# History rows and sample rows projected side by side as 144 columns in the first four units

## The chip, the cores and the metric

One Trainium2 chip, all 8 cores, each running the same program on its own share of the data. The metric is the device time in microseconds of the slowest core.

## What is computed

One inference step of a streaming encoder layer over 2 new streams of 16384 frames and 32 running streams of 32 frames. Weights are shared. Cut to what matters:

```python
hn = rmsnorm(h, g_mix);  proj = hn @ w_in           # 1024 -> 3072
hA, bA, cA, zA, vB, zB = split(proj)                # six sections of 512
u  = cA * hA                                        # mixer A: causal conv of width 3, with history
yA = bA * (uu[0:T]*w0 + uu[1:1+T]*w1 + uu[2:2+T]*w2 + conv_b) * silu(zA)
# mixer B: per group g the trailing mean over 2/4/8/16 frames minus the frame, a 128x128 map, a scale
yB = (pooled @ pool_w[g]) * pool_scale * silu(zB)
h  = h + concat(yA, yB) @ w_out
h  = h + (p @ w_ple) * sigmoid(rmsnorm(h, g_ple) @ w_gate)
return rmsnorm(h, g_final), last 2 rows of u, last 15 rows of vB
```

## The kernel before

Each core takes 4096 frames of one new stream, 16 history rows ahead of them (HALO, whose projections give the first u and v history), and 4 running streams (128 rows, block S0 = 4). The frames are 32 blocks of 128 rows, 512 frames a step. A block is normalised (square1 on ScalarE, stat1 on VectorE, pow1 on GpSimd, scale1), transposed on TensorE or later by a DMA, and copied to hnT. Work runs in units n: step n // 4, channel group c = n % 4. A unit has six projections of 8 matmuls with 512 columns: A0 and A1 (h, C), A2 and A3 (z, B), then two of mixer B (v, z), written here B0 and B1. From unit 4 on each unit also runs the output projection (wout, two times 8 matmuls) of block n - 4, and from unit 5 on gate and ple of block n - 5.

Each engine's program is an order written out by hand, with semaphores. TensorE's results lie in seven PSUM banks taken in turn (use_bank), so a bank waits until the reader of the use seven places back is done; transposes share one more bank (TR), so each waits for the copy of the one before.

Weights come as float32 stages of 512 KB through nine staging views (six stages "in" per unit: 0 to 3 are winA, 4 and 5 are winB), and VectorE or ScalarE converts them (convert_in). In the first four units TensorE waits for the conversions of the unit. A stage's view is free for the next stage when it is converted, and SyncE issues its loads in order, so a late conversion holds all loads behind it: gate 0 waits for stage 5 of unit 3. w_out is loaded as eight DMAs by GpSimd, which convert to bf16 on the way, in unit 2 behind mix_a(2); wout(0) waits for all eight.

In units 0 to 3 the history rows (hnTh) have matmuls of their own with 16 columns (proj with HALO: two sections behind A1, one ahead of B0). The sample block (hnTS) has its projections, section by section with 128 columns (proj_s), after unit 3, between the transposes of blocks 5 to 8 that unit 4 needs, and mixer code of its own (u_copy_s, conv0_s, taps_s, pooled_s, mix_a_s and others) behind that.

```python
if n == 3:
    n_transposes(5); proj_s(0); proj_s(1); n_transposes(6); pool_mm(3)
    for sec in (2, 3, 4): proj_s(sec)
    n_transposes(7); n_transposes(8); proj_s(5)
```

## Time and profile before

| | us |
|---|---|
| median of 2 runs | 663.86 (663.75 to 663.96) |
| the profiled execution | 663.73 |
| its span, slowest core (core 6) | 662.0 |
| spans of the eight cores | 660.5, 659.8, 661.0, 660.9, 660.2, 660.1, 662.0, 659.3 |
| mean granted clock of the eight cores | 0.996, 0.996, 0.996, 0.991, 0.995, 0.996, 0.993, 0.996 |

The span runs from the first to the last instruction of a core. Busy matmuls overlap, since each is longer than the distance between two, so costs are read from starts in the timeline and from the chain, not from busy times. Times below are of core 6, counted from its first instruction. In the code, line 426 is the projection's matmul, 438 that of unit 0's first four, 445 a transpose, 483 the sample's, 508 the output projection's, 469 pooling.

### The profile page before, as it was taken

Reading aid. Unit: us, or ns where it says so; the run is one execution under the profiler, and the core shown is the slowest. Engines: PE = TensorE matmul, PEld = TensorE weight load, DVE = VectorE, ACT = ScalarE, POOL = GpSimd, SP = SyncE. Lnnn points to the kernel's source line nnn. Section 1 sums busy time; section 2 is a strip of 40 time slices with the busy share of each in tenths; the row PEclk is TensorE's granted clock in tenths of the full one; section 3 lists DMA queues with packets and bytes.
Section 4 is the critical chain, followed back from the end, with each engine's and each line's share of the span. In section 5 each row is a group of like instructions: output and inputs, shape, how many; then the busy total and the mean of one; then the engine's idle time right before and its main releaser. Section 6 shows DMA issues by size and latency. Waiting matters only on the chain.

```text
span 662.0 us, 10938 instructions; the slowest of 8 cores (659.3 to 662.0 us)
## 1 busy us (share of the span) xinstructions
PE 622.6 (94%) x3148; PEld 294.7 (45%) x3208; DVE 339.6 (51%) x584; ACT 345.3 (52%) x574; POOL 267.1 (40%) x319
## 2 busy tenths in 40 slices
PE   1879989999999999999999999999999999999992
PEld 1434754444444444444444444444444444444441
DVE  3377668454544544444444544454445444455554
ACT  4466744555555545555555555555555344444552
POOL 2145345533455325433554336423653336422442
PEclk9999989999999999999999999999999999999998
DMA  8994998824453455433353445453333223232122
GB/s 246 313 329 164 228 263 247 233 70 116 116 135 114 127 128 160 128 112 92 100 159 90 119 127 160 127 128 115 83 110 92 59 70 89 80 111 66 65 95 95
DMA packets 73128, 90.42 MB, mean 137 GB/s; under 512 B 52704, under 2 KB 53728, under 8 KB 73072
## 3 DMA queue, kind: packets, MB, share of 16 engines
q1 hardware_dynamic: 22288, 75.31, 34.1%
q10 hardware_dynamic: 49632, 12.33, 11.4%
q0 software_dynamic: 1152, 2.10, 2.1%
q8 instruction: 27, 0.44, 0.3%
q14 instruction: 29, 0.24, 0.1%
HBM read 62.02 MB, written 17.48 MB: 120 GB/s over the span
## 4 chain that ended last, share of the span: by engine, by line
PE 89%; issue 3%; DVE 2%; DMA 2%; POOL 1%; ACT 1%; DVEq 0%; SPq 0%; POOLq 0%; ACTq 0%
PE PB L426 47%; PE PB L508 17%; PE PB L515 17%; PE PB L523 4%; PE PB L438 1%; PE TR L445 1%; DMA xn<-xp 1%; PE PB L469 1%; PE PB L483 1%; DMA hbT<-hb 1%; DVE hnT L878 0%; POOL xo L1297 0%; POOL sB L1253 0%; POOL sA L1253 0%; POOL st L1213 0%
## 5 line engine op out<-in xcount | busy, mean ns | idle before, releaser
L426 PE MATMUL PB<-hnT,winA 128*128 128x512 bf16 x973 | 223.0, 379 | 4.2 <-ACT winA L763 3.1
L1213 POOL TENSOR_TENSOR st<-st,nh 128x1 f32<-128x1 f32 x99 | 57.0, 575 | 253.7 <-DVE st L861 120.0
L426 PEld LDWEIGHTS PB<-hnT,winA 128*128 128x128 bf16 x992 | 96.5, 98 | 119.3 <-issue 4.6
L515 PE MATMUL PB<-wgb,hbT 128*128 128x512 bf16 x516 | 118.5, 379 | 3.2 <-DVE hbT L885 1.8
L508 PE MATMUL PB<-woutb,yT 128*128 128x512 bf16 x499 | 114.1, 379 | 1.7 <-DVE yT L992 1.2
L426 PE MATMUL PB<-hnT,winB 128*128 128x512 bf16 x502 | 115.0, 379 | 0.7
L1297 POOL TENSOR_TENSOR xo<-xo,th 128x1024 f32<-128x1024 f32 x32 | 75.3, 2353 | 27.4 <-DVE th L899 27.4
L515 PEld LDWEIGHTS PB<-wgb,hbT 128*128 128x128 bf16 x528 | 51.4, 98 | 65.4 <-issue 4.0
L892 DVE TENSOR_TENSOR xo<-PB,xo 128x512 f32<-128x512 f32 x66 | 45.6, 691 | 64.2 <-PE PB L508 61.1
L508 PEld LDWEIGHTS PB<-woutb,yT 128*128 128x128 bf16 x512 | 50.0, 98 | 61.6 <-issue 1.4
L426 PEld LDWEIGHTS PB<-hnT,winB 128*128 128x128 bf16 x512 | 49.8, 98 | 59.3
L643 ACT ACTIVATE hb<-xo 128x512 bf16<-128x512 f32 x66 | 41.0, 627 | 47.8 <-DVE xo L892 47.8
L694 ACT ACTIVATE th<-PB,st 128x512 f32<-128x512 f32 x66 | 44.7, 685 | 34.9 <-PE PB L515 23.7
L682 ACT ACTIVATE th<-xo 128x1024 f32<-128x1024 f32 x32 | 33.8, 1057 | 49.4 <-POOL xo L1297 49.4
L922 DVE SCALAR_TENSOR_TENSOR xo<-xo,st,gfin_sb 128x1024 f32<-128x1024 f32 x32 | 45.8, 1432 | 25.8 <-POOL st L1213 25.8
L710 ACT ACTIVATE tA<-UP,prm_sb 128x512 f32<-128x512 f32 x32 | 26.0, 813 | 62.3 <-DVE UP L936 62.3
L1241 POOL TENSOR_TENSOR yT<-tA 128x512 bf16<-128x512 f32 x32 | 41.3, 1290 | 24.5 <-DVE tA L951 23.4
L899 DVE SCALAR_TENSOR_TENSOR th<-th,PB 128x512 f32<-128x512 f32 x64 | 41.2, 683 | 17.1 <-PE PB L523 15.3
L951 DVE TENSOR_TENSOR tA<-PB,tA 128x512 f32<-128x512 f32 x32 | 22.1, 690 | 53.2 <-PE PB L426 53.1
L936 DVE TENSOR_TENSOR UP<-PB,UP 128x512 f32<-128x512 f32 x32 | 22.1, 692 | 52.9 <-PE PB L426 52.9
L722 ACT ACTIVATE VP<-PB 128x512 f32<-128x512 f32 x32 | 19.0, 595 | 42.0 <-issue 34.0
L634 ACT ACTIVATE hn<-xn,st 128x1024 bf16<-128x1024 f32 x29 | 33.1, 1142 | 6.2 <-POOL st L1213 6.2
(127 smaller groups left out, 588.7 us busy)
## 6 DMA issues: line engine op xcount, KB each, us to landing
xn<-xp SPq DMA_DIRECT2D x32, 512.0 KB, 6.3
xo<-xp SPq DMA_DIRECT2D x32, 512.0 KB, 3.9
yp<-xo SPq DMA_DIRECT2D x31, 512.0 KB, 3.1
xo<-w_in SPq DMA_DIRECT2D x9, 512.0 KB, 10.3
pin<-ppT SPq DMA_DIRECT2D x8, 512.0 KB, 5.9
yT<-w_in SPq DMA_DIRECT2D x6, 512.0 KB, 10.2
woutb<-w_out POOLq DMA_DIRECT2D x8, 256.0 KB, 18.4
th<-w_in SPq DMA_DIRECT2D x3, 512.0 KB, 11.4
```

The source lines that it names most:

```text
L426: mm = e.matmul(dst[:, 0:n], lhsT=wts[:, c, k, r * 128:(r + 1) * 128], rhs=src[:, k, 0:n], start=(k == 0), stop=(k == 7))
L508: mm = e.matmul(b[:, :], lhsT=yT_of(i)[:, k, j * 128:(j + 1) * 128], rhs=woutb[:, k, hf * 512:(hf + 1) * 512], start=(k == 0), stop=(k == 7))
L515: mm = e.matmul(b[:, :], lhsT=hbT[:, k, :], rhs=wgb[:, k, hf * 512:(hf + 1) * 512], start=(k == 0), stop=(k == 7))
L643: e.activation(out=hb[:, hf * 512:(hf + 1) * 512], in_=xo[:, q % NXO, hf * 512:(hf + 1) * 512], func=AF.Copy).then_inc(a_hb, 1)
L682: e.activation(out=th[:, :], in_=xo[:, q % NXO, :], func=AF.Square, accum_out=st3[:, q:q + 1]).then_inc(a_sq3, 1)
L694: e.activation(out=th[:, hf * 512:(hf + 1) * 512], in_=bank("G", q, hf)[:, :], func=AF.Tanh, scale=st2[:, q:q + 1]).then_inc(a_th, 1)
L892: e.tensor_tensor(out=x, in0=bank("W", q, hf)[:, :], in1=x, op=ALU.add).then_inc(v_add, 1)
L899: e.scalar_tensor_tensor(out=t, in0=t, scalar=1.0, in1=bank("P", q, hf)[:, :], op0=ALU.add, op1=ALU.mult).then_inc(v_gp, 1)
L922: e.scalar_tensor_tensor(out=x, in0=x, scalar=st3[:, q:q + 1], in1=gfin[:], op0=ALU.mult, op1=ALU.mult).then_inc(v_fin, 1)
L1213: e.tensor_tensor(out=col, in0=col, in1=nh[:, :], op=ALU.pow).then_inc(done, 1)
L1241: e.tensor_tensor(out=yT_of(i)[:, c, :], in0=tA3[:, :], in1=tA2[:, :], op=ALU.mult).then_inc(g_ya, 1)
L1297: e.tensor_tensor(out=x, in0=x, in1=th[:, :], op=ALU.add).then_inc(g_add, 1)
```

## The change

The normalised history rows and the sample rows lie side by side in one tile of 144 columns (hnTX). proj_s(n) runs once in each of units 0 to 3 and projects both with the unit's channel group: six sections of 8 matmuls with 144 columns, in two banks (h, C, B; then z, v, z). In units 1 to 3 it stands between A1 and A2, in unit 0 behind B1. The 16-column matmuls are gone, and so is the sample part after unit 3. The sample's mixer work is cut into four parts, one a unit, with scratch in wgb and hbT; the history products now come out of the same banks. The loads of blocks 4 and 8 stand earlier in SyncE's queue, blocks 5 to 8 are normalised and transposed in units 2 and 3, and conversions of gate weights are spread over unit 3 and unit 4. The core of the diff:

```diff
@@ -76,8 +76,10 @@
         hn = [sb(f"hn{i}", [128, D], BF16) for i in range(2)]
         hb = sb("hb", [128, D], BF16)
         hnT = [sb(f"hnT{i}", [128, 8, 512], BF16) for i in range(2)]
-        hnTh = sb("hnTh", [128, 8, HALO], BF16)
-        hnTS = sb("hnTS", [128, 8, 128], BF16)
+
+        NS = HALO + 128
+        hnTX = sb("hnTX", [128, 8, NS], BF16)
+        hnTh, hnTS = hnTX[:, :, 0:HALO], hnTX[:, :, HALO:NS]
         yTS = sb("yTS", [128, 8, 128], BF16)
         yT = [sb(f"yT{i}", [128, 8, 512], BF16) for i in range(2)]
...
+        scr = wgb[:, 4:8, :].bitcast(F32).rearrange("p k n -> p (k n)")
+        tS3, tS2 = scr[:, 0:512], scr[:, 512:1024]
+        uh = scr[:, 1024:1168]
+        sa1, sb1, sa0 = [scr[:, o:o + 4 * t].rearrange("p (s t) -> p s t", s=4)
+                         for o, t in ((1168, 34), (1304, 32), (1432, 32))]
+        tB3s = wgb[:, 7, 512:1024]
+        tS1 = hbT[:, :, :].bitcast(F32).rearrange("p k n -> p (k n)")
...
+                    if k == 5:
+                        e.wait_ge(a_hhn, 1)
+                        take_tr("halo", 0)
+                        transposes(hn[0], 0, 8, HALO).then_inc(pe_th, 1)
...
+            def proj_s(n):
+
+                c = n % 4
+                secs = [(winA, 0), (winA, 1), (winA, 3), (winA, 2), (winB, 0), (winB, 1)]
+                for half in range(2):
+                    b = take("S", n, half)
+                    for o, (wts, r) in enumerate(secs[3 * half:3 * half + 3]):
+                        for k in range(8):
+                            mm = e.matmul(b[:, o * NS:(o + 1) * NS], lhsT=wts[:, c, k, r * 128:(r + 1) * 128],
+                                          rhs=hnTX[:, k, :], start=(k == 0), stop=(k == 7))
+                    mm.then_inc(pe_s, 1)
...
-                        e.wait_ge(a_hhn, 1)
-                        take_tr("halo", 0)
-                        transposes(hn[0], 0, 8, HALO).then_inc(pe_th, 1)
...
-                    if n < 4:
-                        e.wait_ge(v_hT, 1)
-                        for r in range(2):
-                            proj(take("hA", n, r), winA, c, r, hnTh, HALO, pe_hA)
...
-                if 5 <= n <= NU:
+                if 4 <= n <= NU:
                     pool_mm(n - 1)
+                if n == 4:
+                    pool_mm_s()
+                if 1 <= n < 4:
+                    wait_converted(e, ("in", c, 4))
+                    wait_converted(e, ("in", c, 5))
+                    proj_s(n)
                 if 1 <= n < NU:
                     for r in (2, 3):
                         proj(take("A", n, r), winA, c, r, src, 512, pe_a)
+                if n == 3:
+                    n_transposes(6)
+                if n == 0:
+                    wait_converted(e, ("in", c, 4))
+                    wait_converted(e, ("in", c, 5))
+                    proj(take("B", n, 0), winB, c, 0, src, 512, pe_b)
+                    n_transposes(S0)
+                    proj(take("B", n, 1), winB, c, 1, src, 512, pe_b)
+                    e.wait_ge(v_hT, 1)
+                    e.wait_ge(v_nT, S0 + 1)
+                    proj_s(n)
                 if 1 <= n < 4:
                     pool_mm(n - 1)
-                if n < NU:
+                if n == 2:
+                    n_transposes(5)
+                if n == 3:
+                    n_transposes(7)
+                if 0 < n < NU:
                     if n in w_at:
                         wout(w_at[n])
-                    if n < 4:
-                        wait_converted(e, ("in", c, 4))
-                        wait_converted(e, ("in", c, 5))
-                        proj(take("hB", n), winB, c, 0, hnTh, HALO, pe_hB)
-                    if n == 4:
-                        pool_mm_s()
                     proj(take("B", n, 0), winB, c, 0, src, 512, pe_b)
+                    if n == 3:
+                        n_transposes(8)
                     proj(take("B", n, 1), winB, c, 1, src, 512, pe_b)
                 if n <= NU and n in w_at and not o_by_dma(w_at[n]):
                     o_transposes(w_at[n])
...
-                    n_transposes(5)
-                    proj_s(0)
-                    proj_s(1)
-                    n_transposes(6)
-                    pool_mm(3)
-                    for sec in (2, 3, 4):
-                        proj_s(sec)
-                    n_transposes(7)
-                    n_transposes(8)
-                    proj_s(5)
...
+                if n < 4:
+                    e.wait_ge(v_hu, n + 1)
...
+            square1(S0)
+            u_copy(0)
+            silu_a(0)
+            scale1(S0)
+            convert_in(("in", 1, 2))
+            v_copy(0)
+            silu_b(0)
+            convert_in(("in", 1, 3))
             for n in range(4):
-                u_copy(n)
+                if n == 3:
+                    square1(6)
                 if n >= 1:
-                    e.wait_ge(v_hu, n)
-                e.wait_ge(pe_hA, 2 * n + 1)
-                e.activation(out=t16h[:, 0:HALO], in_=bank("hA", n, 0)[:, 0:HALO], func=AF.Copy).then_inc(a_hh, 1)
-                conv0(n)
-                if n == 1:
-                    square1(S0)
-                if n == 3:
-                    square1(5)
-                silu_a(n)
-                if n < 3:
-                    convert_in(("in", n + 1, 2))
-                    convert_in(("in", n + 1, 3))
-                if n == 1:
-                    scale1(S0)
-                if n == 3:
-                    scale1(5)
-                    square1(6)
-                e.wait_ge(pe_hB, n + 1)
-                e.activation(out=VP[gof(n)][:, 0, 0:16], in_=bank("hB", n)[:, 0:HALO], func=AF.Copy).then_inc(a_hv, 1)
-                v_copy(n)
+                    u_copy(n)
                 if n == 3:
                     scale1(6)
-                silu_b(n)
+                    square1(7)
+                if n in (1, 2):
+                    convert_in(("in", n + 1, 2))
+                u_copy_s(n)
+                conv0(n)
+                conv0_s(n)
+                silu_a_s(n)
+                v_copy_s(n)
+                silu_b_s(n)
+                if n == 2:
+                    square1(5)
+                if n >= 1:
+                    silu_a(n)
+                if n in (1, 2):
+                    convert_in(("in", n + 1, 3))
+                if n == 2:
+                    scale1(5)
+                if n == 3:
+                    scale1(7)
+                    square1(8)
+                    scale1(8)
+                if n >= 1:
+                    v_copy(n)
+                    silu_b(n)
                 if n < 3:
                     convert_in(("in", n + 1, 5))
-            u_copy_s()
-            square1(7)
-            for c in range(4):
-                conv0_s(c)
-            scale1(7)
-            silu_a_s()
-            square1(8)
-            v_copy_s()
-            scale1(8)
             square1(9)
...
+            def u_mul_s(c):
+                e.wait_ge(a_su, c + 1)
+                e.tensor_tensor(out=USA[:, 4 * c:4 * c + 4, 2:34], in0=streams(bank("S", c, 0)[:, NS + HALO:2 * NS]),
+                                in1=streams(uh[:, HALO:NS]), op=ALU.mult).then_inc(v_su, 1)
...
+            def pooled_s(n):
+
+                g = gof(n)
+                V = VSA[:, 4 * g:4 * g + 4, :]
+                e.wait_ge(a_sv, n + 1)
+                if g >= 2:
+                    e.wait_ge(g_ss, 4 if g == 3 else 7)
+                    fin = sums_s(g)[1][:, :, 16:48]
+                elif g == 1:
+                    e.tensor_tensor(out=sa1, in0=V[:, :, 14:48], in1=V[:, :, 13:47], op=ALU.add).then_inc(v_ss, 1)
+                    e.wait_ge(v_ss, 1)
+                    e.tensor_tensor(out=sb1, in0=sa1[:, :, 2:34], in1=sa1[:, :, 0:32], op=ALU.add).then_inc(v_ss, 1)
+                    e.wait_ge(v_ss, 2)
+                    fin = sb1
+                else:
+                    e.tensor_tensor(out=sa0, in0=V[:, :, 16:48], in1=V[:, :, 15:47], op=ALU.add).then_inc(v_ss, 1)
+                    e.wait_ge(v_ss, 3)
+                    fin = sa0
...
+                if k == 4:
+                    e.wait_ge(g_sya, 4)
+                    e.wait_ge(pe_sm, 1)
                 convert(("gate", k), wgb[:, k, :], prm[:, 8 + k:9 + k])
 
+            e.wait_ge(pe_th, 1)
+            e.tensor_copy(out=hnTh, in_=TR[:, :].rearrange("p (k t) -> p k t", k=8)[:, :, 0:HALO]).then_inc(v_hT, 1)
             for n in range(4):
                 if n == 0:
-                    e.wait_ge(pe_th, 1)
-                    e.tensor_copy(out=hnTh[:], in_=TR[:, :].rearrange(
-                        "p (k t) -> p k t", k=8)[:, :, 0:HALO]).then_inc(v_hT, 1)
-                else:
-                    pooled(n - 1)
-                halo_u(n)
+                    stat1(S0)
+                if n == 3:
+                    stat1(6)
                 u_mul(n)
-                if n in tr_at:
-                    copy_hnT(tr_at[n])
                 if n < 3:
                     convert_in(("in", n + 1, 0))
+                if n == 0:
+                    convert_in(("in", n + 1, 1))
+                    copy_hnT(S0)
+                halo_u(n)
+                u_mul_s(n)
+                if n in (1, 2):
+                    convert_in(("in", n + 1, 1))
+                if n == 3:
+                    stat1(7)
                 taps(n)
-                if n == 1:
-                    stat1(S0)
-                if n == 3:
+                taps_s(n)
+                b_mul_s(n)
+                if n == 2:
                     stat1(5)
                 if n >= 1:
+                    pooled(n - 1)
+                    if gof(n - 1) >= 2:
+                        pooled_s(n - 1)
+                if n == 3:
+                    stat1(8)
+                    copy_hnT(6)
+                b_mul(n)
+                if n >= 1:
                     mix_b(n - 1)
+                if n == 2:
+                    copy_hnT(5)
+                if n == 3:
+                    copy_hnT(7)
                 if n < 3:
-                    convert_in(("in", n + 1, 1))
-                b_mul(n)
+                    convert_in(("in", n + 1, 4))
                 if n == 3:
-                    stat1(6)
+                    convert_gate(0)
                 if gof(n) < 2:
                     window_sum(n)
-                if n < 3:
-                    convert_in(("in", n + 1, 4))
-            copy_hnT(5)
+                    pooled_s(n)
+                if n == 3:
+                    copy_hnT(8)
             pooled(3)
-            copy_hnT(6)
-            stat1(7)
-            u_mul_s()
-            for c in range(4):
-                taps_s(c)
-            mix_b(3)
-            b_mul_s()
-            stat1(8)
-            for k in (0, 1):
-                convert_gate(k)
-            copy_hnT(7)
-            copy_hnT(8)
             stat1(9)
-            for k in (2, 3):
-                convert_gate(k)
+            convert_gate(1)
...
-                if n == 4:
-                    pooled_s()
-                else:
+                if n > 4:
...
-                    for k in (4, 5):
+                    for k in (2, 3, 4, 5):
...
+            pow1(S0)
...
+                if n == 2:
+                    pow1(5)
+                if n == 3:
+                    pow1(6)
+                    pow1(7)
                 if n >= 1:
                     v_hist(n - 1)
-                if n == 1:
-                    pow1(S0)
                 if n == 3:
-                    pow1(5)
+                    pow1(8)
                 mix_a(n)
-                if n == 3:
-                    pow1(6)
+                mix_a_s(n)
                 if n == 2:
 
                     e.wait_ge(a_sq1, 4)
@@ -1328,11 +1341,8 @@
                         e.dma_start(out=woutb[:, k, :], in_=w_out[k * 128:(k + 1) * 128, :]).then_inc(d_wo, 16)
                 if gof(n) >= 2:
                     window_sum(n)
+                    sums_of_sample(n)
             v_hist(3)
-            for q in (7, 8):
-                pow1(q)
-            mix_a_s()
-            sums_of_sample()
...
+            load_xn(4)
             load_in(1, 0, 6)
-            load_xn(4)
             load_in(2, 0, 6)
             load_xn(5)
             load_in(3, 0, 4)
             load_xn(6)
             load_in(3, 4, 6)
             load_xn(7)
+            load_xn(8)
             load_stage(("gate", 0))
-            load_xn(8)
             load_stage(("gate", 1))
             load_xn(9)
             load_stage(("gate", 2))
```

## Rows read from the trace of the kernel before

**Rows 1.** The page, share of the chain that ended last, by engine

```profile
PE 89%; issue 3%; DVE 2%; DMA 2%; POOL 1%; ACT 1%; DVEq 0%; SPq 0%; POOLq 0%; ACTq 0%
```

**Rows 2.** The comparison of cores: span, mean granted TensorE clock

```profile
core 3: 660.9 us, clock 0.991
...
core 6: 662.0 us, clock 0.993
```

**Rows 3.** TensorE's waits, 0 to 110 us: us in total, times, longest

```profile
PE PB L426 <- ACT winA L763: 3.1, 2, 1.7
...
PE TR L445 <- ACT hn L634: 2.5, 1, 2.5
...
PE PB L469 <- DVE tB L982: 0.8, 1, 0.8
```

**Rows 4.** Timeline of TensorE: start us, duration, line, count

```profile
29.00 0.35 PE L445 MATMUL TR<-idb,hn 16*128 16x16 bf16 x8
...
53.15 0.55 PE L426 MATMUL PB<-hnTh,winA 128*128 128x16 bf16 x16
...
53.55 0.61 PE L445 MATMUL TR<-idb,hn 128*128 128x128 bf16 x8
...
86.67 1.01 PE L445 MATMUL TR<-idb,hn 128*128 128x128 bf16 x8 [2.53 <-ACT hn L634]
...
90.59 3.40 PE L426 MATMUL PB<-hnT,winA 128*128 128x512 bf16 x15
...
97.73 2.32 PE L508 MATMUL PB<-woutb,yT 128*128 128x512 bf16 x10
```

**Rows 5.** The chain in order of time: start us, us, line, count

```profile
54.16 3.45 PE PB L426 x16
...
57.61 0.22 PE PB L469
...
72.93 0.45 PE TR L445 x8
...
73.38 3.57 PE PB L483 x64
```

**Rows 6.** Groups of ScalarE by form, 28 to 91 us: busy us, mean ns

```profile
L710 ACT ACTIVATE tA<-UP,prm_sb 128x512 f32<-128x512 f32 x4 | 3.3, 814 | 10.3 <-DVE UP L936 10.3
...
L702 ACT ACTIVATE UP<-PB 128x512 f32<-128x512 f32 x4 | 2.4, 589 | 4.0 <-PE PB L438 4.0
...
L788 ACT ACTIVATE t16h<-PB 128x16 f32<-128x16 f32 x4 | 0.7, 183 | 3.6 <-PE PB L426 3.6
```

**Rows 7.** Timeline of VectorE, conversions, taps and b_mul(2)

```profile
35.83 2.98 DVE L1057 TENSOR_SCALAR winB<-th,prm_sb 128x256 bf16<-128x256 f32 x4
...
45.59 0.75 DVE L942 SCALAR_TENSOR_TENSOR tA<-UP,prm_sb,tA 128x512 f32<-128x512 f32 x1 [0.23 <-ACT tA L710]
...
61.04 0.68 DVE L951 TENSOR_TENSOR tA<-PB,tA 128x512 f32<-128x512 f32 x1
...
63.93 1.13 DVE L1057 TENSOR_SCALAR winB<-xo,prm_sb 128x256 bf16<-128x256 f32 x4
...
80.00 0.35 DVE L1011 SCALAR_TENSOR_TENSOR tA<-pT,prm_sb,tA 128x128 f32<-128x128 f32 x1
```

**Rows 8.** W_out's DMAs by line: issue ns, first and last start; to landing

```profile
L1328 POOL DMA_DIRECT2D woutb<-w_out x8: 533/565/737, 64.7 to 68.6; - x8
...
DMA to landing us min/median/max: 10.5/18.4/28.7
```

**Rows 9.** Busy time in two stretches; last columns clock, DMA share, GB/s

```profile
58.00:66.00 8.00, 7.82 (x50) 3.64 (x50) 7.69 (x16) 6.01 (x14) 3.48 (x5) 1.00 0.02 9
...
66.00:98.00 32.00, 28.75 (x304) 21.00 (x305) 18.97 (x46) 19.89 (x33) 13.99 (x25) 0.95 1.04 242
```

**Rows 10.** Timeline of SyncE's queue, issue of gate 0

```profile
63.84 0.33 SPq L1426 DMA_DIRECT2D xo<-w_gate  x1
```

**Rows 11.** The stretches again, 85 to 90 us, granted clock third from last

```profile
85.00:90.00 5.00, 3.33 (x34) 3.35 (x35) 2.96 (x6) 2.19 (x3) 4.43 (x8) 0.66 1.08 238
```

More of the change, by code:

```diff
@@ L469, in pool_mm @@
                 e.matmul(b[:, :], lhsT=pwb[:, gof(n), :], rhs=tB3[:, :], start=True, stop=True).then_inc(pe_m, 1)
-            def proj_s(sec):
-                b = take("S", sec)
-                if sec == 0:
-                    e.wait_ge(v_nT, S0 + 1)
-                for c in range(4):
-                    o = c if sec < 4 else gof(c)
-                    for k in range(8):
-                        if sec < 4:
-                            w = winA[:, c, k, sec * 128:(sec + 1) * 128]
-                        else:
-                            w = winB[:, c, k, (sec - 4) * 128:(sec - 3) * 128]
-                        mm = e.matmul(b[:, o * 128:(o + 1) * 128], lhsT=w, rhs=hnTS[:, k, :],
-                                      start=(k == 0), stop=(k == 7))
-                mm.then_inc(pe_s, 1)
+            def proj_s(n):
[8 more added lines that the diff above has]
+                    mm.then_inc(pe_s, 1)
             def pool_mm_s():
@@ L745, in silu_a_s @@
[L745 to L757 removed]
+                return ap.rearrange("p (s t) -> p s t", s=4)
@@ new lines, in v_copy_s, with silu_b_s @@
+            def v_copy_s(n):
+                g = gof(n)
+                e.wait_ge(pe_s, 2 * n + 2)
+                e.activation(out=VP[g][:, 0, 0:16], in_=bank("S", n, 1)[:, NS:NS + HALO], func=AF.Copy).then_inc(a_hv, 1)
+                e.activation(out=VSA[:, 4 * g:4 * g + 4, 16:48], in_=streams(bank("S", n, 1)[:, NS + HALO:2 * NS]),
+                             func=AF.Copy).then_inc(a_sv, 1)
+            def silu_b_s(n):
+                g = gof(n)
+                e.wait_ge(pe_s, 2 * n + 2)
+                e.activation(out=tS1[:, g * 128:(g + 1) * 128], in_=bank("S", n, 1)[:, 2 * NS + HALO:3 * NS],
+                             func=AF.Silu).then_inc(a_szb, 1)
```

194 lines of the change are left out of this document (75 added, 119 removed).

## The prediction, made before the changed kernel was run

> **What bounds the kernel now.** I read the page first: TensorE makes up 89% of the chain of work that ended last [rows 1]. The kernel is a stream of matmuls, and a change is worth what it takes out of that stream or out of its gaps. The profiled execution lasts 663.73 us, 1.73 us more than its span of 662.0 us, and stands 0.13 us under the median of 663.86 us. The comparison of cores comes next: core 6 is the slowest, and with core 3 it has the lowest mean clock [rows 2].
>
> The waits of TensorE then say where the gaps are. The three largest are 3.1 us for converted input weights (two waits), 2.5 us for the normalised rows of block 8, 0.8 us for unit 0's pooled rows [rows 3]. They lie ahead of 90 us. From 97.73 us on, where block 0's output projection starts [rows 4], what the stream does is the same before and after. So I ask when that projection will start. It needs the work of the early units done, their mixer results, and all eight pieces of w_out.
>
> **What the matmuls cost.** Sixteen of 512 columns take 3.45 us, 0.216 each. Sixty-four of 128 columns take 3.57 us, 0.056 each. Eight transposes take 0.45, a pooling matmul 0.22 [rows 5]. The line between the first two is 0.42 ns a column, so one of 144 columns costs 0.0625 us. A unit's first two projections of history rows, 16 matmuls of 16 columns, take 53.55 - 53.15 = 0.40 us [rows 4], 0.025 each.
>
> Removed: 96 matmuls of 16 columns, 2.4 us, and 192 of 128 columns, 10.7 us. Added: 192 of 144 columns, 12.0 us, as 3.0 us in each of four units. Net 1.1 us less. The Trainium skill's page "TensorE: Matmul & The Clock Gate", section "Back-to-back issue gap", says that in a real stream of weight loads and matmuls one of 128 columns comes every 81 ns or so. By it the 192 would cost 15.6 us or more, at least 3.6 us above my sum. The row above is such a stream and shows 56 ns: the trace disagrees, and I keep the row.
>
> **Where the stream will stand.** I lay the new order out with those prices, on core 6, and write A, B for pairs of projections (3.45 us each).
>
> Unit 0. The first projections and the history transposes end at 29.35 as now [rows 4]. The sample block's load is moved ahead of unit 1's weights, so its normalised rows should be ready at about 31.1, when B's first half is done. Then 0.45 for transposes, B's second half, 3.0 for the sample: the stream is at 36.4. This covers the first wait for unit 1's weights, 1.7 us [rows 3].
>
> Unit 1. A0 and A1: 39.85. Now the stream needs winB of unit 1, half of which VectorE converts, and VectorE is late. Its order in unit 0 becomes a chain that begins when half the sample matmuls are through (34.9): ScalarE's copy of 144 columns, 0.28 by the line between 16 and 512 columns, the history product, ScalarE's first tap 0.81 [rows 6], two taps of 0.75, two sample taps of 0.35 [rows 7], two products of 0.3 and 0.7, and only then the conversion. With 0.1 us at each handover it starts at 39.95. It took 2.98 us where GpSimd's product ran beside it and 1.13 us where none did [rows 7]; here mix_a(0) runs beside it, so I take 2.98. The stream stands from 39.85 to 42.95: a new wait of 3.1 us (1.3 at the low price).
>
> Then sample 3.0, A 3.45, 0.5 of waiting because pooled(0) has slipped behind the sample taps, 0.22, B 3.45: unit 2 starts at 53.6. A, sample, A, 9.9 us: 63.6. A wait of 0.7 for pooled(1), 0.22, 1.0 for the normalised block 5, 0.45, B: unit 3 starts at 69.35. A, sample, A: 79.25. Then 0.45 for transposes, 1.3 of waiting for pooled(2), 0.22, 1.1 because the single transpose bank is handed over late, 0.45, half of B, 0.45, the other half, 0.6 for the last copy. Unit 4 starts at 87.3; now it starts at 90.59 [rows 4], so it gains 3.3 us. With 6.9 us for its A projections, 0.45 for block 9 and 0.44 for two pooling matmuls, the stream would reach the output projection at 95.1, against 97.73.
>
> **What waits there.** GpSimd issues w_out's eight pieces behind mix_a(2), the first at 64.7. The last is issued at 68.6 and lands 28.7 us later, at 97.3 [rows 8], only 0.4 us before it is used. It shows as no wait, but it has no slack. Now b_mul(2), which mix_a(2) needs, ends at 61.7 [rows 7], after A3 of unit 2 at 57.6 [rows 5]. In the new order A3 ends at 63.6 and b_mul(2), behind pooled(1) and pooled_s(1), at 65.1: 3.4 us later. The sample's product mix_a_s(2) adds 0.4. The first piece goes at 68.5.
>
> How long the pieces take is the unknown. From first issue to last landing it is 32.6 us now, so the late end is 101.1. But the DMA engines stand idle from 58 to 66 us and are full from 66 to 98 [rows 9]. In the new order the first gate block waits for the last winB half, which ScalarE converts at about 71.7; its issue goes from 63.84 [rows 10] to 71.8. Block 8's load, now beside it, goes into the idle time. So w_out is alone for 3.3 us. If two busy queues share the engines by halves, those 3.3 us save as much again: early end 97.8, and 97.3 if the issue is not held by the longer form of GpSimd's product. I take 98.3, nearer the early end. The Trainium skill's page "DMA: Bandwidth & Descriptors" says of arbitration that each engine takes turns between the queues that have work. By that rule the early end is right and the result some 1 us lower. No row of before shows w_out alone.
>
> **The sum.** Output projection at 98.3 instead of 97.73: +0.6. The sample's pooling matmul no longer lies between it and B: -0.2. Together +0.4.
>
> The clock. On core 6 the stream stood for 2.5 us before 86.67, and the eight transposes then took 1.01 us where those of block 4 at 53.55 took 0.61 [rows 4]. The granted clock from 85 to 90 us was 0.66 of full [rows 11], so part of it at the lower level of 1.2 GHz: 5 x 0.34 = 1.7 us at most. Of eight cores, core 3 and core 6 show a mean clock under 0.995: 0.991 and 0.993 [rows 2]. The change has two gaps of this kind on each core, 3.1 us at 40, which also delays w_out, and 3.2 us before the output projection. The time is that of the slowest of eight cores, so I add 1.2 us, a good part of one fall. Forecast: 663.73 + 0.4 + 1.2 = 665.3 us.
>
> **Rivals.**
> 1. Forecast: w_out takes the place of the waits. 665.3, from 663.6 (early end, no fall) to 667.5 (both falls). Chance 0.5.
> 2. w_out comes early, because it has the engines to itself at first and then meets less traffic. The output projection starts at 95.1 to 96.5: 663.73 - 2.8 = 660.9 to 662.3. For it: the idle engines before 66. Against it: an issue 3.8 us later, and gate blocks beside it from 72. Chance 0.2.
> 3. Slower, by one mechanism: w_out drains no faster than now, the software queue being slow by itself. It lands at 101.1, +3.4 - 0.2, with the same term for the clock 668.1. It decides once the drain is over 31 us. Chance 0.18.
> 4. The change doesn't do what it says: ScalarE and VectorE, each with some 2 us more in every early unit, hold the stream so that unit 4 starts no earlier than 90.6. For it: the wait at winB and the four that follow it. Then the stream saves only what lies behind 90.6, 0.2 us less 0.2 for a third pooling matmul, and pays the clock: 663.7 to 666. Chance 0.1.
> The last 0.02 are for neither.
>
> **Range and chances.** 661.5 to 668.5 leaves out the best of case 2 and the worst of case 3. 2% of this kernel is 13.3 us, about what its measurement can tell from no change. The three largest waits make 6.4 us and the work removed 1.1; no sum of cases reaches 13.3 on either side. Faster 0.01, same 0.97, slower 0.02.
>
> **What would show it.** Right: TensorE's waits at line 426 for winA gone, a wait of 2 to 3 us before unit 1's sample matmuls on VectorE's winB; w_out's first issue near 68.5; unit 4 started at 86 to 89; a wait at line 508 that ends at 97 to 101. Wrong: unit 4 after 90, sample matmuls over 70 ns each, w_out issued before 66 or landed before 95, or a wait for gate blocks ahead of the first gate projection.

## The result, and the profile after

The changed kernel takes 668.76 us (median), the kernel before 663.60 in the same comparison. The ratio is 1.0072, 95% interval 1.006 to 1.0085: 4.8 us slower by the ratio and 5.2 by the medians, within the 2% of "same". Two of the twelve executions of the changed kernel fell in a slower state of the chip (691 and 792 us); the ratios here and below leave such executions out, and without them this median is 668.3. That is 3.0 us above the forecast of 665.3 and just under the upper end of its range, 668.5; the median of all twelve lies 0.3 us beyond it.

| | before | after |
|---|---|---|
| profiled execution, us | 663.73 | 667.68 |
| span of its slowest core | 662.0 (core 6) | 666.0 (core 1) |
| output projection starts on that core | 97.73 | 102.94 |
| from there to the end of the span | 564.3 | 563.1 |
| unit 4 starts, slowest core / all cores | 90.59 / 87.5 to 90.6 | 92.57 / 89.5 to 92.7 |

On all eight cores the output projection now starts at 98.3 to 102.9, where it was 95.6 to 97.7. What lies behind it takes 562.8 to 563.6 us. So the loss arises ahead of 103 us. The comparison of cores:

```profile
core 1: 666.0 us, clock 0.993
core 2: 661.4 us, clock 0.994
```

The page, share of the chain that ended last by engine, against [rows 1]:

```profile
PE 88%; DMA 4%; DVE 2%; issue 2%; ACT 2%; POOL 1%; SPq 0%; DVEq 0%; POOLq 0%; ACTq 0%
```

The share of DMA has doubled; its rows are those of `xn`, below. TensorE's waits on core 1 up to 110 us, against [rows 3]:

```profile
PE PB L478 <- DVE tB L993: 5.1, 3, 2.5
...
PE PB L488 <- DVE winB L1063: 3.1, 1, 3.1
PE TR L454 <- ACT hn L637: 2.9, 2, 2.0
```

The 3.1 us for winA are gone. In their place stand 3.1 us for winB, and the pooled rows (line 478) cost 5.1 where they cost 0.8. The timeline of TensorE, core 1, against [rows 4]:

```profile
36.06 1.16 PE L488 MATMUL PB<-hnTX,winB 128*128 128x144 bf16 x16
37.06 3.62 PE L431 MATMUL PB<-hnT,winA 128*128 128x512 bf16 x16
43.76 2.16 PE L488 MATMUL PB<-hnTX,winA 128*128 128x144 bf16 x32 [3.08 <-DVE winB L1063]
...
52.89 0.58 PE L478 MATMUL PB<-tB,pwb 128*128 128x512 bf16 x1 [2.52 <-DVE tB L993]
53.27 5.05 PE L431 MATMUL PB<-hnT,winB 128*128 128x512 bf16 x16
58.16 3.62 PE L431 MATMUL PB<-hnT,winA 128*128 128x512 bf16 x16
...
86.53 0.38 PE L478 MATMUL PB<-tB,pwb 128*128 128x512 bf16 x1 [1.75 <-DVE tB L993]
...
92.57 3.61 PE L431 MATMUL PB<-hnT,winA 128*128 128x512 bf16 x16 [0.91 <-DVE hnT L890]
98.18 0.61 PE L454 MATMUL TR<-idb,hn 128*128 128x128 bf16 x8 [1.99 <-ACT hn L637]
...
102.94 3.61 PE L513 MATMUL PB<-woutb,yT 128*128 128x512 bf16 x16 [0.26 <-issue]
```

The B pair at 53.27 takes 4.89 us to the next start instead of 3.45. It stands behind a gap of 2.5 us, and its stretch has 0.68 of the granted clock (third from last column), so part of it ran at 1.2 GHz (the columns are those of [rows 11]: the stretch, busy times, then clock, DMA share and GB/s):

```profile
53.00:58.00 5.00, 5.00 (x17) 1.96 (x17) 2.79 (x6) 0.60 (x1) 2.44 (x4) 0.68 1.05 325
```

VectorE, core 1, shows why both gaps are there. It comes to winB only when it has done unit 0's mixer. GpSimd's product mix_a(0), from 41.2 to 42.4, runs beside that conversion, and GpSimd's window sums, from 43.1 to 48.0, beside the two conversions for winA that follow:

```profile
40.35 0.68 DVE L964 TENSOR_TENSOR tA<-PB,tA 128x512 f32<-128x512 f32 x1
40.95 2.36 DVE L1063 TENSOR_SCALAR winB<-th,prm_sb 128x256 bf16<-128x256 f32 x4
43.23 0.68 DVE L949 TENSOR_TENSOR UP<-PB,UP 128x512 f32<-128x512 f32 x1
43.83 1.88 DVE L1063 TENSOR_SCALAR winA<-pin,prm_sb 128x512 bf16<-128x512 f32 x2
...
46.29 2.03 DVE L1063 TENSOR_SCALAR winA<-xo,prm_sb 128x512 bf16<-128x512 f32 x2
48.24 0.98 DVE L955 SCALAR_TENSOR_TENSOR tA<-UP,prm_sb,tA 128x512 f32<-128x512 f32 x1
...
51.48 0.68 DVE L985 SCALAR_TENSOR_TENSOR tB<-sB,VP 128x512 bf16<-128x512 f32 x1
```

The last row is pooled(0), for which TensorE waits at 52.89. At the other end, the chain in order of time shows what block 9's transposes wait for. Its load stands behind gate 0 in SyncE's order, gate 0 waits for the last conversion of unit 3's winB by ScalarE, and the load then takes 16 us in full queues; in the kernel before it was issued at 71.6 and landed at 81.0.

```profile
75.03 1.19 ACT winB L772 x3
76.22 0.50 ACT winB L772
76.79 0.33 SPq L1436
...
77.83 16.15 DMA xn<-xp
94.17 1.16 ACT hn L632 x2
```

W_out, which the forecast put on the path, is not on it. Compare the issues and landings on core 1 with [rows 8]: the last issue at 75.5 and the slowest landing, 21.5 us, give 97.0 at the latest, and the projection at 102.94 waits 0.26 us for "issue" only.

```profile
L1341 POOL DMA_DIRECT2D woutb<-w_out x8: 533/562/782, 71.6 to 75.5; - x8
...
DMA to landing us min/median/max: 5.5/11.9/21.5
```

### The profile page after: what moved, and what is told of

Its sections match the earlier page's. It is cut to its first block, busy times and chain, and to the rows that moved or that the text cites. A ratio compares the mean times of both kernels' runs of the same rounds, so it can differ in the third digit from the quotient of the medians.

```text
span 666.0 us, 10864 instructions; the slowest of 8 cores (661.4 to 666.0 us)
## 1 busy us (share of the span) xinstructions
PE 624.8 (94%) x3112; PEld 292.3 (44%) x3112; DVE 341.8 (51%) x590; ACT 347.2 (52%) x582; POOL 267.3 (40%) x322
## 3 DMA queue, kind: packets, MB, share of 16 engines
q1 hardware_dynamic: 22288, 75.31, 33.6%
## 4 chain that ended last, share of the span: by engine, by line
PE 88%; DMA 4%; DVE 2%; issue 2%; ACT 2%; POOL 1%; SPq 0%; DVEq 0%; POOLq 0%; ACTq 0%
PE PB L431 45%; PE PB L513 17%; PE PB L520 17%; PE PB L528 4%; DMA xn<-xp 4%; PE PB L443 1%; PE TR L454 1%; PE PB L478 1%; PE PB L488 1%; ACT winB L772 0%; POOL st L1223 0%; DVE winB L1063 0%; POOL xo L1307 0%; ACT hn L637 0%; DVE hnT L890 0%
## 5 line engine op out<-in xcount | busy, mean ns | idle before, releaser
L431 PE MATMUL PB<-hnT,winB 128*128 128x512 bf16 x512 | 117.5, 382 | 0.0
L513 PE MATMUL PB<-woutb,yT 128*128 128x512 bf16 x512 | 115.7, 379 | 1.5 <-DVE yT L1003 1.2
L913 DVE SCALAR_TENSOR_TENSOR th<-th,PB 128x512 f32<-128x512 f32 x64 | 41.2, 683 | 18.3 <-PE PB L528 16.9
```

Of the source, the lines that this page charges most:

```text
L431: mm = e.matmul(dst[:, 0:n], lhsT=wts[:, c, k, r * 128:(r + 1) * 128], rhs=src[:, k, 0:n], start=(k == 0), stop=(k == 7))
L513: mm = e.matmul(b[:, :], lhsT=yT_of(i)[:, k, j * 128:(j + 1) * 128], rhs=woutb[:, k, hf * 512:(hf + 1) * 512], start=(k == 0), stop=(k == 7))
L913: e.scalar_tensor_tensor(out=t, in0=t, scalar=1.0, in1=bank("P", q, hf)[:, :], op0=ALU.add, op1=ALU.mult).then_inc(v_gp, 1)
```

## The experiments

Five theories for the 4.8 us: the two gaps in unit 1 come from winB's conversion alone (A); they cost by the clock (B); they come from the dependence that the shared matmul makes, since unit 0's mixer of 512 columns now waits for the sample block (C); the loss at the end is block 9's load and the traffic around it (D); or it is VectorE beside GpSimd (E). "After" below is the changed kernel, 1.0072; ratios are to the kernel before. 0.001 is 0.66 us.

**E1, theory A: convert winB early.**

```diff
                     copy_hnT(S0)
+                    convert_in(("in", n + 1, 4))
...
-                if n < 3:
+                if n in (1, 2):
                     convert_in(("in", n + 1, 4))
```

> Edit: VectorE converts its half of unit 1's winB right behind the copy of the sample's transposes, ahead of the history product and taps, where it stood idle for 3.2 us in the changed kernel. Theory A (the time is lost where TensorE waits in unit 1 for VectorE's conversion, 3.1 to 3.8 us on every core, and for the fall of the clock that follows): the wait goes from 3.1 us to under 1 us, its rest being the bank that b_mul(0) frees. Since pooled(0) is held by GpSimd's sums too, part comes back as a longer wait there (from 1.3 or 2.5 to about 2.5 us). Net 2 to 3 us less than the changed kernel, 665.5 to 666.5. Rival B (the loss is in the sum of many slipped steps and GpSimd's sums set unit 1's end): under 0.7 us less, 668.

Measured: 670.03 us, 1.0089 (1.0061 to 1.0116): no gain, where 2 to 3 us were expected. The wait before the second sample matmuls fell from 3.1 to 0.6 us, but that for pooled(0) grew to 4.4, and the B pair behind it took 6.1 us. The timeline of TensorE, core 4:

```profile
41.05 2.16 PE L488 MATMUL PB<-hnTX,winA 128*128 128x144 bf16 x32 [0.60 <-DVE tA L964]
...
52.06 0.59 PE L478 MATMUL PB<-tB,pwb 128*128 128x512 bf16 x1 [4.39 <-DVE tB L993]
52.44 6.29 PE L431 MATMUL PB<-hnT,winB 128*128 128x512 bf16 x16
```

VectorE, the same core:

```profile
35.32 1.14 DVE L1063 TENSOR_SCALAR winB<-th,prm_sb 128x256 bf16<-128x256 f32 x4 [2.25 <-DMA th<-w_in]
...
40.23 0.68 DVE L964 TENSOR_TENSOR tA<-PB,tA 128x512 f32<-128x512 f32 x1
...
45.75 1.54 DVE L955 SCALAR_TENSOR_TENSOR tA<-UP,prm_sb,tA 128x512 f32<-128x512 f32 x1
47.39 1.57 DVE L958 SCALAR_TENSOR_TENSOR tA<-UP,prm_sb,tA 128x512 f32<-128x512 f32 x1
```

The conversion took 1.14 us where GpSimd was idle, against 2.36. But the window sums still ran from 43.3 to 48.4, and now unit 1's taps lay beside them, at 1.54 and 1.57 instead of 0.75. Theory A falls: pooled(0) let TensorE go on at 52.06 instead of 52.89, since b_mul(0), on which GpSimd's queue depends, stayed at 40.2. The clock took back the rest, which makes theory B a part of the answer. The pooling matmul and the B pair behind the longer gap took 5.2 to 6.5 us on all eight cores, where 3.7 is the undisturbed time, and on six cores it fell once more in unit 3: their mean clock is 0.989 to 0.991, against 0.993 to 0.994 on the cores of the changed kernel.

**E2, theory D: block 9's load ahead of the gate blocks.**

```diff
             load_xn(8)
+            load_xn(9)
             load_stage(("gate", 0))
             load_stage(("gate", 1))
-            load_xn(9)
```

> Edit: the load of block 9 is issued ahead of gates 0 and 1 in SyncE's queue, so that it no longer waits behind gate 0 for the last winB stage of unit 3. Theory: in the changed kernel block 9's rows land so late (issued at 77.8, landed at 94.0 on the slowest core) that its transposes hold unit 4 by 0.3 to 2.0 us, by core. With the edit the load is issued near 70 and landed before 85, the wait at block 9's transposes is gone, and the slowest core gains 1 to 2 us: about 667. Rival: the time is set by what follows (w_out or the bank hand-over), and the wait moves to the output projection unchanged: 668.8.

Measured: 667.73 us, 1.0055 (1.0035 to 1.0076). The wait for block 9 is gone (at most 0.2 us on any core), and the slowest core's output projection starts at 101.58. But a wait of 1.16 us has come behind it, since the last gate stage landed late. The chain in order of time, core 1:

```profile
83.27 24.96 DMA pin<-w_gate
...
109.00 0.17 DVE yTS L1055
```

TensorE's timeline, the same core:

```profile
110.26 3.61 PE L431 MATMUL PB<-hnT,winA 128*128 128x512 bf16 x16 [1.16 <-DVE yTS L1055]
```

The gain is some 1 us, and the two intervals overlap, so it is not certain; part of the wait only moved to the next load in the same full queues.

**E3, theory B: fill the gap.** One projection of unit 1 is computed twice, 1.73 us of work in the place of idle time; nothing else changes.

```diff
+                        b = take("A", n, 1)
+                        if n == 1:
+                            for k in range(8):
+                                e.matmul(b[:, 0:512], lhsT=winA[:, c, k, 128:256], rhs=src[:, k, 0:512], ...)
-                        proj(take("A", n, 1), winA, c, 1, src, 512, pe_a)
+                        proj(b, winA, c, 1, src, 512, pe_a)
```

> Edit: in unit 1 the C projection's eight matmuls of 512 columns run twice, the first time for nothing, which adds 1.73 us of work in the 3.1 us gap before the sample matmuls. The output is unchanged. If the fall of the clock after that gap (granted clock 0.59 to 0.77 of full for 4 us on most cores, or on some after the next gap) costs the 1.2 to 1.5 us that I put down for it, TensorE with more work is faster: the gap is 1.4 us, no fall follows there, and the time is 0.5 to 1.5 us under the changed kernel's, 667.3 to 668.3. If the fall is hidden by the later wait for pooled(0), the time is the same within 0.3 us, and the wait for pooled(0) grows by what the clock gives back.

Measured: 670.05 us, 1.0083 (1.0065 to 1.01). The wait for winB fell from 3.1 to 1.3, but on core 7 that for pooled(0) was 2.7 and B behind it took 4.8 us, 52.81 to 57.58: the low clock stood behind the second gap as before. On five other cores unit 1 had no fall, but unit 3 had: from the pooling matmul to unit 4 it took 7.6 to 7.7 us instead of 6.0. So the fall moved and did not go away. The 1.7 us of added work filled idle time; the 0.7 us by which the ratios differ is inside the intervals. How much the clock costs in all this run can't say, since the second gap stayed.

**E4: pooled rows ahead of the sample's taps on VectorE.**

```diff
                 taps(n)
-                taps_s(n)
-                b_mul_s(n)
                 if n == 2:
                     stat1(5)
                 if n >= 1:
                     pooled(n - 1)
+                taps_s(n)
+                b_mul_s(n)
```

> Edit: in each early unit VectorE computes the pooled rows of the unit before ahead of the sample's taps and product, not behind them. Theory: the waits for pooled rows (1.3 to 2.5 us in unit 1, 0.9 in unit 2, 1.75 in unit 3) come from 1.0 us of sample work put in front of them. Expected: the second and third wait shrink by 0.9 each, the first only as far as GpSimd's sums allow; b_mul ends at the same time. In sum 1 to 2 us less, about 667. Rival: GpSimd's sums or what follows in VectorE's queue set them, and the time stays at 668.8.

Measured: 666.88 us, 1.0041 (1.0025 to 1.0056), 2 us better than after. The three waits of line 478 fell from 5.1 to 2.5 us. On core 2, whose waits are shown, 1.4 us came back as a wait for the transpose bank (0.2 before this edit) and 2.6 as the wait for block 9 (up to 2.0 before it). TensorE's waits, core 2:

```profile
PE TR L454 <- ACT hn L637: 4.1, 3, 2.6
PE PB L488 <- DVE winB L1063: 3.1, 1, 3.1
PE PB L478 <- DVE tB L993: 2.5, 3, 1.6
PE TR L454 <- DVE hnT L890: 1.4, 1, 1.4
```

**E5, theory E: E4, and GpSimd's window sums of unit 0 ahead of its product.** They need only v, which is there early.

```diff
+                if n == 0:
+                    window_sum(n)
                 mix_a(n)
                 mix_a_s(n)
```

> Edit: as e4 (pooled rows ahead of the sample's taps), and GpSimd computes unit 0's window sums ahead of its product mix_a(0) instead of behind it; it stood idle for 10 us before that product. Theory C (after the first runs): what ends unit 1 is pooled(0), which comes at 50 to 53 us in every kernel whatever is done to the gap before it (with winB converted early the gap only moved there, 4.4 us), and it is late because GpSimd's sums start behind mix_a(0), hence behind b_mul(0), hence behind half of the sample matmuls. Expected: sums done by 44 instead of 48, unit 1's pooling matmul at 49 to 49.8 instead of 50.9 in e4, 1 us less than e4: 665.5 to 666. Rival: VectorE's own queue (conversions and taps slowed beside GpSimd) sets it, and it stays at e4's 666.9.

Measured: 669.84 us, 1.0087 (1.0071 to 1.0103), 3 us worse than E4. The sums, 37.3 to 42.4 us on core 4, now lie beside unit 0's taps. VectorE's timeline:

```profile
37.42 1.47 DVE L958 SCALAR_TENSOR_TENSOR tA<-UP,prm_sb,tA 128x512 f32<-128x512 f32 x1
38.82 1.14 DVE L1018 SCALAR_TENSOR_TENSOR wgb<-pT,prm_sb,wgb 128x128 f32<-128x128 f32 x1
40.07 1.09 DVE L1021 SCALAR_TENSOR_TENSOR wgb<-pT,prm_sb,wgb 128x128 f32<-128x128 f32 x1
```

A tap of 0.75 took 1.47 and two of 0.35 took 1.14 and 1.09, so b_mul(0) came 2.2 us later and the wait for winB grew to 5.5 us (6.2 on core 6). Behind it the clock fell on every core: 48 matmuls of 144 columns took 4.7 to 5.9 us instead of 3.0. Theory E is a part: what GpSimd overlaps is paid on VectorE. Running it earlier changed which instruction paid, and hardly the sum. On core 4, what VectorE's instructions between 35 and 52 us took beyond their undisturbed times adds up to 3.9 us after the change, 3.9 in E1 and 4.1 here.

The Trainium skill, page "SBUF — State Buffer", section "Who interferes with whom", has a mechanism that fits: a VectorE instruction with two inputs in SBUF and a GpSimd instruction that reads SBUF use one port exclusively, and the later one blocks until the first is done. The trace agrees in size: a sum lasts 1.05 to 1.3 us, and none of the taps shown is longer by more than 0.82. B_mul(0), which reads one of its inputs from PSUM, kept its 0.68 beside a sum (41.47 in this run).

**E6, theory C: the history rows of unit 0 apart.** Unit 0's 24 matmuls of 16 columns stand again behind the first half of B; its sample matmuls have 128 columns; units 1 to 3 keep their 144. So conv0(0), the taps and b_mul(0) no longer wait for the sample block. Two moves come with it: VectorE converts winB right behind b_mul(0), and GpSimd's window sums of unit 0 stand right behind mix_a(0), both ahead of the sample's mixer work. The core of the edit:

```diff
                     proj(take("B", n, 0), winB, c, 0, src, 512, pe_b)
+                    proj_h()
                     n_transposes(S0)
...
-                                          rhs=hnTX[:, k, :], start=(k == 0), stop=(k == 7))
+                                          rhs=hnTX[:, k, lo:NS], start=(k == 0), stop=(k == 7))
```

> Edit, undoing one part of the change in unit 0 alone: the history rows have their own 24 matmuls of 16 columns again, behind B0, and the sample rows 48 of 128 columns; so the history product, convolution, b_mul(0), VectorE's winB conversion and GpSimd's sums no longer wait for the sample matmuls. Units 1 to 3 keep the 144 columns. Theory C: the cost of the change is the dependence that the shared matmul puts on unit 0's mixer, not the matmuls. b_mul(0) ends at 36 to 37 instead of 41, the wait at winB (3.1 us) is gone, unit 1's pooling matmul comes at 47 to 48.5 instead of 51.4 to 53.4, and no fall of the clock follows: 3.5 to 5 us less than the changed kernel, 663.5 to 665. Rival A (the placement between A's pairs costs it, since each unit's sample taps delay pooled rows): under 1.5 us less. Rival O: the output projection then waits for w_out or block 9 and gives most of it back.

Measured: 664.92 us, 1.0009 (0.9998 to 1.0021), 4.2 us better than after by the ratios. VectorE's timeline, core 3:

```profile
34.18 0.75 DVE L993 SCALAR_TENSOR_TENSOR tA<-UP,prm_sb,tA 128x512 f32<-128x512 f32 x1 [1.38 <-ACT tA L733]
...
35.97 0.69 DVE L1002 TENSOR_TENSOR tA<-PB,tA 128x512 f32<-128x512 f32 x1 [0.17 <-DVE tA L996]
36.57 2.98 DVE L1101 TENSOR_SCALAR winB<-th,prm_sb 128x256 bf16<-128x256 f32 x4
```

B_mul(0) comes at 35.97 instead of 40.35 (core 1 above). On this core the wait for pooled(0) fell to 0.66 us and that for winB to 2.54, now for ScalarE's half; on the eight cores they are at most 1.0 and 1.7 to 2.5. The expected end of the winB wait and of the falls of the clock did not come. The gain is the 3.5 to 5 us that theory C expected: most of the loss comes with one dependence in one unit. How much of it the two moves bring by themselves is not shown; with the dependence kept, early moves of the same work brought nothing (E1) or cost 3 us (E5).

**E7: E6, E4 and E2 together.**

> Edit: e6 and, with it, the two edits that gained by themselves, pooled rows ahead of the sample's taps (e4) and block 9's load ahead of the gate stages (e2). Theory C: they remove separate waits (unit 0's chain, slipped pooled rows in units 1 to 3, block 9) and nearly add up: 2 to 3 us less than e6, 661 to 662.5, at or under the kernel before (663.6 to 664.4). Rival: they hide each other, and it stands within 0.7 us of e6.

Measured: 663.31 us, 0.9985 (0.997 to 1.0). That is 1.6 us better than E6, less than the 2 to 3 expected: the gains of E4 and E2 add up in part. The output projection starts at 95.2 to 98.1. The wait of 1.25 us of E2's kind shows on three cores.

**E8, theory D again: w_out issued at the start of unit 2**, on the changed kernel.

> Edit on the changed kernel: GpSimd issues w_out's eight loads at the start of unit 2 instead of behind its products, so 7 to 9 us earlier (near 63 instead of 71.6), into the time when the DMA engines are idle. My forecast had w_out's landing as what the output projection waits for; by it this gains what it gives in time, 3 us and more. Rival, which the trace of the changed kernel speaks for (last piece landed at 93 to 97, the projection at 98 to 103 behind the wait for block 9's transposes): w_out itself is no wait any more, and the gain is at most what block 9's load gets from emptier queues, 0.5 to 1.5 us: 667.3 to 668.3.

Measured: 665.93 us, 1.0027 (1.0016 to 1.0038), 3.0 us better than after. Busy time in two stretches of the changed kernel, core 1; the last columns are clock, DMA share and GB/s:

```profile
60.00:70.00 10.00, 8.60 (x74) 5.25 (x71) 7.18 (x19) 8.13 (x18) 3.42 (x7) 1.00 0.01 3
70.00:85.00 15.00, 14.41 (x112) 8.61 (x112) 7.74 (x20) 10.13 (x23) 7.23 (x13) 1.00 0.73 119
```

And of this kernel, the same core:

```profile
60.00:70.00 10.00, 8.21 (x72) 5.02 (x70) 8.35 (x23) 5.95 (x13) 7.78 (x14) 1.00 0.86 111
70.00:85.00 15.00, 13.03 (x103) 7.75 (x101) 8.31 (x23) 11.22 (x24) 1.79 (x4) 1.00 1.04 250
```

The gain has the size that my forecast's reading gave, 3 us, but another mechanism: no core of the changed kernel waits for w_out. W_out was not late; its place in the queues was bad. Issued into the ten idle microseconds it is out of the way, the engines then move 250 GB/s where they moved 119, and what comes behind lands sooner: the loads of `xn`, 16.1 and 20.9 us on core 1 after the change, take 7.9 and 13.5 here. Block 9's wait is gone, and so is the one that E2 met later.

**E9 and E10: all four together, with the history rows apart (E9) and shared (E10).**

> The history rows of unit 0 apart, pooled rows ahead of the sample's taps, block 9's load ahead of the gate blocks (the third combination, which took 663.3), and now w_out issued at the start of unit 2 as well. If the gain of the early w_out is that its 2 MB use the idle DMA time from 60 to 70 us, so that the rest (block 9, gate blocks, block 8's outputs) lands sooner, then in this version only the wait of up to 0.45 us for block 9 and the 1.25 us wait before the transposes behind 104 us can go: 0.5 to 1.5 us, 662.0 to 662.8, W starting at 95 to 97.5 on every core. If instead the early w_out gains by another way that adds to all else, the full 2.8 us show: 660.5. If w_out issued at the start of unit 2 holds up GpSimd's products (4 us of issuing), nothing is gained: 663.3 or more.

> The same without the first part: history and sample rows share their 144 columns in unit 0 as in the changed kernel, with the pooled rows first, block 9's load ahead and w_out early. It tells what the shared matmul costs when every repair around it is made. If the dependence costs 3.9 us by itself whatever stands around it, this one takes 3.5 to 4.5 us more than its twin with the rows apart, about 665.5 to 666.5. If the costs overlap (the wait for block 9 was partly made by the late stream), only 2 to 3 us more, 664 to 665. If the repairs make up for the dependence: no more than 1 us apart.

Measured: E9 661.24 us, 0.9964 (0.9953 to 0.9974), the fastest of all and 0.36% under the kernel before; it lies between the two cases expected, 662.0 to 662.8 and 660.5, and its gain over E7 is 1.4 us by the ratios. E10 664.34 us, 1.0006 (0.9997 to 1.0015). They are 3.1 us apart, near the middle case of what was expected. E10 also lacks the two moves that came with E6, so the 3.1 us are the price of the shared matmul together with what it keeps in its old place. TensorE's waits of E9, core 4:

```profile
PE PB L491 <- ACT winB L802: 1.7, 1, 1.7
PE PB L479 <- DVE tB L1031: 0.9, 2, 0.6
```

The two waits of line 479 are those of units 2 and 3; there is none for pooled(0). E10, timeline of TensorE, core 0:

```profile
43.31 2.16 PE L488 MATMUL PB<-hnTX,winA 128*128 128x144 bf16 x32 [3.08 <-DVE winB L1063]
...
51.52 0.38 PE L478 MATMUL PB<-tB,pwb 128*128 128x512 bf16 x1 [1.60 <-DVE tB L993]
```

So two waits of unit 1 make the difference: 3.1 instead of 1.7, and 1.6 instead of none, 3.0 us together. The clock does not make it: the cores without a fall start the output projection at 97.0 to 98.0 in E10 (cores 0, 2, 4, 7; mean clock 0.997) and at 94.3 to 95.5 in E9 (cores 0, 1, 2; 0.996).

In E9 the output projection starts at 94.3 to 96.8, and every core needs 562.8 to 562.9 us behind it. The loss of the shared columns is thus one of unit 0. That they gain in units 1 to 3 is not shown: E9 also has the early w_out, and no run gives that to the kernel before.

## Where the prediction was wrong and where it was right

The class, within 2%, is right, and the time is at the upper end of the range. The size of the change is not right: 1.6 us of loss were forecast and 4.8 measured, three times as much, by another path than the one forecast. That the range held is luck. Its steps against core 1:

| step | forecast | measured |
|---|---|---|
| 48 matmuls of 144 columns | 3.0 | 3.0 (34.06 to 37.06) |
| unit 1 starts | 36.4 | 37.06 |
| wait for winB | 3.1, to 42.95 | 3.08, to 43.76 |
| wait for pooled(0) | 0.5 | 2.52 (on the eight cores 1.3 or 2.5) |
| B behind it | 3.45 | 4.89 |
| unit 2 / unit 3 / unit 4 start | 53.6 / 69.35 / 87.3 | 58.16 / 74.27 / 92.57 |
| waits pooled(1), block 5, pooled(2) | 0.7, 1.0, 1.3 | 0.87, 0.90, 1.75 |
| waits transpose bank, last copy | 1.1, 0.6 | 0.25, 0.91 |
| block 9 | 0.45 of work, no wait | 1.99 of waiting |
| stream reaches the output projection | 95.1 | 102.94 |
| w_out, first issue to last landing | 68.5 to 98.3 | 71.6 to at most 97.0 |

- **Right: the matmul prices, the winB wait with its cause, and the sum of the small waits of units 2 and 3.** 144 columns took 62.5 ns each (48 in 3.00 us), as the line through the measured rows gave. The size of the winB wait is in part luck: the conversion began 1.0 us later than forecast and took 2.36 us instead of 2.98. The 2.98 of the kernel before had GpSimd's first sum beside it (37.5 to 38.7) and not only the product, as I had read it. The five small waits add up to 4.7 us in both columns, with errors of up to 0.85 that cancel.
- **The step "0.5 of waiting because pooled(0) has slipped behind the sample taps" failed.** It was mis-sized: 2.52 us. It let VectorE go on at undisturbed prices behind the winB conversion. But beside GpSimd's sums the two conversions for winA took 1.88 and 2.03 us, which in E6, with the sums earlier, took 1.30 and 0.87, and the first tap took 0.98. I had weighed both prices for winB, 2.98 and 1.13, and not for what stands behind it.
- **"I add 1.2 us, a good part of one fall" was near in size and only partly in place.** It named a gap at 40 us and one before the output projection; the first stood, the second did not. The clock fell on seven of the eight cores in unit 1, and on core 3 in unit 3. On cores 0, 2, 4, 5 and 6 the fall stood behind the winB gap: 48 sample matmuls took 4.6 to 4.9 us instead of 3.0, and the wait for pooled(0) was 1.3 us instead of 2.5, which hid most of it. On cores 1 and 7 it stood behind the gap of pooled(0), where nothing hid it; on core 1 it cost 1.44 us (4.89 less 3.45). Of the 7.8 us by which the stream came later than 95.1, unit 1 holds 3.9: 2.0 for pooled(0), 1.4 for the clock, 0.5 beside.
- **"With ... 0.45 for block 9" omitted a wait.** The text traced that gate 0 is held until 71.8, and did not go on to the load that SyncE has behind it. That load went out at 77.83 instead of 71.6 and landed at 94.0: 1.99 us. The order of GpSimd's queue was worked out, that of SyncE's behind gate 0 was not.
- **The main claim, "w_out takes the place of the waits", fell.** It was issued 3.1 us later than I said and drained in at most 25.4 us, where I took 29.8 and 29.3 as the early end. So rival 3 falls too, and rival 2 had the transfer right and the stream wrong. It landed at least 5.9 us before it was needed, since the stream itself was late. E8 shows that it does cost, as traffic ahead of block 9. The Trainium skill, page "DMA: Bandwidth & Descriptors", section "Queues, rings and completion order", says that each DMA engine takes turns between the queues that have work; by that rule I had put the result lower. The drain came out on its side, but w_out also had the engines to itself for 5.2 us (71.6 to gate 0's issue at 76.8) and not for 3.3, and no run here separates the two.
- **Rival 4 was the mechanism**, ScalarE and VectorE holding the stream, and unit 4 at 89.5 to 92.7 meets "after 90" on seven of eight cores. It had 0.1, and its time, 663.7 to 666, was low: it counted no loss ahead of 90.6 and no block 9.
- **"What the stream does is the same before and after" behind the output projection** missed by 1.2 us in favour of the change: 564.3 to 563.1, of which 0.22 are the sample's pooling matmul and 0.6 a wait for a DMA of `hb` that core 6 had before. It hid part of the loss: 5.2 at 103 us, 4.0 in the span.

## What to carry to other kernels

Merging two small matmuls into one joins their inputs too: ask what the earlier of the two fed, and what is queued behind that; here a saving of 1.1 us of matmuls came with a loss of 3 to 4 us, because one early unit's mixer had to wait for a block that came late (E6 and E9 against E10). Such a merge is safer where both inputs are there anyway. When a wait is taken away on an engine whose instructions last longer beside those of another, price every instruction that will then lie beside the other engine, not only the one that moved; and when a load is held, follow its queue down to the next load that anyone waits for, and look for idle DMA time that a large, patient transfer could use.

## What was not expected of the hardware

- GpSimd's product and sums of 512 columns, 1.05 to 1.3 us each, lengthened VectorE's instructions beside them: a tap from 0.75 to 1.54 and 1.57, a sample tap from 0.35 to 1.14, a pair of conversions for winA from 0.87 to 2.03, and winB's four conversions from 1.14 to 2.36 or 2.98. Moving either engine's work earlier moved the price and left its sum, 3.9 to 4.1 us (E1, E5).
- W_out slowed the loads beside it when it shared the full engines: two 512 KB loads of `xn` took 16.1 and 20.9 us against 7.9 and 13.5 in E8, and the last gate stage took 21.9 us after the change and 25.0 in E2 against 17.2. The page counts w_out as 2.10 MB, the bf16 written, and half of what is read; it held the 16 engines for 2.2% of the span, 14.7 us, while the 75.31 MB of the hardware queue took 33.6%. For each MB counted that is 2.3 times as much.
- Not settled: what the falls of the clock cost in all. No run took both gaps of unit 1 away with the shared matmul kept. In E6 the first one still stood, 2.5 us on core 3, and behind it 32 matmuls of 144 columns took 3.6 us instead of 2.0. A gap does not always bring a fall: in E10 four cores went through gaps of 3.1 and 1.6 us without one (granted clock 1.00 from 30 to 110 us on core 0).
